# A two-block transformer program on one core: input projections taken in pairs at the front of two mixers, other PSUM banks for some early attention scores, other places for some weight splits and a table load, and waits on fewer events

### What does this kernel compute?

```python
def first_block(x, ...):
    h = x
    for layer in range(DEPTH):
        h = h + 0.5 * swiglu(rms_norm(h, norm_ffn[layer, 0]), ...)
        hn = rms_norm(h, norm_mix[layer])
        h = h + (pool_fox_mixer(hn, ...) if layer % 2 == 0 else mla_mixer(hn, ...))
        h = h + 0.5 * swiglu(rms_norm(h, norm_ffn[layer, 1]), ...)
    return rms_norm(h, norm_final)

def blocked_attention(q, k, v, scale, chunk, log_decay=None):
    ...
        logits = jnp.einsum('bqhd,bkhd->bhqk', q_blk, k).astype(jnp.float32)
        if log_decay is not None:
            logits = logits + (args[2][..., None] - fk[:, :, None, :])
        ...
        p = jax.nn.softmax(logits, axis=-1)
        return jnp.einsum('bhqk,bkhd->bqhd', p.astype(v.dtype), v)
...
def mlstm_mixer(h, w_in, b_if, g_head, w_out):
    proj = h @ w_in
    q, k, v, ig, fg, og = jnp.split(proj, [...], axis=-1)
    ...
    h_out = num / jnp.maximum(jnp.abs(den), jnp.exp(-m_t))[..., None]
    h_out = rmsnorm(h_out, g_head).reshape(B, T, H * M_DV)
    return (h_out * jax.nn.sigmoid(og)) @ w_out
```

### What does the change do?

The first two projection units of `fox` and of `mlstm` are taken together: for each pair of input chunks up to the fourth TensorE works for both units, and then finishes one unit and the other (`tlin_two`). The scores of units 2 and 3 of `fox` go to banks `A[2]` and `A[3]`, and those of unit 2 of `mla` to `A[1]`, so these units wait for no earlier exponentials; `bank_free` gives the wait of the others, and `values` has a wait of its own where it writes a bank that held scores. In `mla` heads 1 and 3 are copied out of PSUM by ScalarE instead of VectorE, the splits of five weight tiles move to other places in the orders of ScalarE and VectorE, and a dummy exponential (ahead of which the table of the exponential is loaded) moves from the middle of `mla` to the end of `ffn2`. In `mlstm` the heads start when all projections but the last have been evacuated, and the last is waited for by head 1; `w_out` first works on banks `A[0]` and `A[1]` for four chunks, then waits for the gated heads, then does the rest; and in `measure` VectorE waits for the sums of squares three operations later. Left out of the diff below: `diagonal`, `exponents` and `maxima` take their bank from `score_bank` instead of `G[n % 2]`, and `w_out` gets the parameter `early_at=1`.

```diff
@@ -553,6 +553,21 @@
...
+        def score_bank(name, n):
+            if name == "fox" and n in (2, 3):
+                return A[n]
+            if name == "mla" and n == 2:
+                return A[1]
+            return G[n % 2]
+        def bank_free(name, n):
+            extra = {"fox": (2, 3), "mla": (2,)}.get(name, ())
+            if n < 2 or n in extra:
+                return 0
+            return BASE[name] + (n - 3 if n - 2 in extra else n - 1)
@@ -577,7 +592,7 @@
...
-            return i < 4 or i % 2 == 0
+            return i % 2 == 0
@@ -951,7 +966,36 @@
...
-            def tlin(name, entry, firsts):
+            def tlin_two(name, entries):
+                banks, views = [], []
+                for tile, u, _, _ in entries:
+                    t, q = T0[name] + tile, tl[0]
+                    tl[0] += 1
+                    if q >= 4:
+                        pe.wait_ge(tlin_out, q - 3)
+                    pe.wait_ge(lo_done[u], n_of[t, u])
+                    banks.append(TB[q % 4][:, 0:S])
+                    views.append(half_views(t, u)[1:])
+                def chunks(k, part):
+                    sh, sl = views[k]
+                    for i in part:
+                        wait_chunk(name, i)
+                        c = CHUNKS[i]
+                        last = mm3(banks[k], sh[:, c, :], sl[:, c, :], xh[:, c, :], xl[:, c, :], i == 0, i == KC - 1)
+                    return last
+                for part in ((0, 1), (2, 3)):
+                    if part[0]:
+                        turn_stream(name, 1)
+                    for k in range(2):
+                        chunks(k, part)
+                for k in range(2):
+                    chunks(k, range(4, KC)).then_inc(used[entries[k][1]], 1)
+            def tlin(name, entry):
                 tile, u, _, _ = entry
@@ -961,10 +1005,6 @@
...
                 for i, c in enumerate(CHUNKS):
-                    if firsts:
-                        if i == 2:
-                            turn_stream(name, 1)
-                        wait_chunk(name, i)
                     last = mm3(TB[q % 4][:, 0:S], sh[:, c, :], sl[:, c, :], xh[:, c, :], xl[:, c, :], i == 0, i == KC - 1)
...
@@ -1042,7 +1082,7 @@
...
                             part(i, q)
-                        if i == 1:
+                        if i == early_at:
                             early()
...
@@ -1096,6 +1136,8 @@
...
                     pe.wait_ge(unit_n, BASE[name] + n - 1)
+                if score_bank(name, n + 1) is A[n % 2]:
+                    pe.wait_ge(unit_e, BASE[name] + n + 2)
                 for l in range(4 // (t + 1)):
@@ -1107,27 +1149,27 @@
...
                 t, heads = unit_of(name, n)
-                if n >= 2:
-                    pe.wait_ge(unit_e, BASE[name] + n - 1)
+                if bank_free(name, n):
+                    pe.wait_ge(unit_e, bank_free(name, n))
                 w = (t + 1) * P
...
                     q, k = pairs(h_)
-                    mm(G[n % 2][:, l * w:(l + 1) * w], q[:, t * P:(t + 1) * P], k[:, 0:w], start=l == 0, stop=False)
-                diagonal(n, mask, t).then_inc(unit_s, 1)
+                    mm(score_bank(name, n)[:, l * w:(l + 1) * w], q[:, t * P:(t + 1) * P], k[:, 0:w], start=l == 0, stop=False)
+                diagonal(name, n, mask, t).then_inc(unit_s, 1)
...
                 t, heads = unit_of(name, n)
-                if n >= 2:
-                    pe.wait_ge(unit_e, BASE[name] + n - 1)
+                if bank_free(name, n):
+                    pe.wait_ge(unit_e, bank_free(name, n))
                 w = (t + 1) * P
                 for l, h_ in enumerate(heads):
-                    o = G[n % 2][:, l * w:(l + 1) * w]
+                    o = score_bank(name, n)[:, l * w:(l + 1) * w]
                     mm(o, pick_r[:, h_:h_ + 1].to_broadcast([P, P]), rows_of[:, 0:w], start=l == 0, stop=False)
...
                     mm3(o, qh[:, at], ql[:, at], kh[:, 0:w], kl[:, 0:w], False, False)
-                diagonal(n, mask, t).then_inc(unit_s, 1)
+                diagonal(name, n, mask, t).then_inc(unit_s, 1)
@@ -1153,10 +1195,10 @@
...
                 pe.wait_ge(gain_ready, 3)
-                for i, e in enumerate(TLIN["fox"]):
-                    tlin("fox", e, i == 0)
-                    if i == 1:
-                        turn_factor(1)
+                tlin_two("fox", TLIN["fox"][:2])
+                turn_factor(1)
+                for e in TLIN["fox"][2:]:
+                    tlin("fox", e)
                 small_sums("fox_f", A[3])
@@ -1305,11 +1347,13 @@
...
                 logf = mls["logf"]
-                order = [0, 1, 2, 3, 4, 5, 6, 9, 7, 8] + list(range(10, len(by_tile)))
+                order = [1, 2, 3, 4, 5, 6, 9, 7, 8] + list(range(10, len(by_tile)))
                 for i in order:
                     _, _, what, e = by_tile[i]
-                    if what == "t":
-                        tlin("mlstm", e, i == 0)
+                    if i == 1:
+                        tlin_two("mlstm", [by_tile[0][3], e])
+                    elif what == "t":
+                        tlin("mlstm", e)
                     else:
@@ -1335,7 +1379,7 @@
...
                 pe.wait_ge(event("ml_top_lo"), 1)
-                pe.wait_ge(tlin_out, tl[0])
+                pe.wait_ge(tlin_out, tl[0] - 1)
@@ -1351,6 +1395,8 @@
...
                             pe.wait_ge(w_done, i - 1)
+                        if i == 1:
+                            pe.wait_ge(tlin_out, tl[0])
                         q, k = mls["q"][:, i // 2, :], (mls["k"], k_odd)[i % 2][:, i // 2, :]
@@ -1367,8 +1413,8 @@
...
                 pe.wait_ge(o_out, ML_H)
-                pe.wait_ge(event("ml_mix"), 4)
-                w_out("mlstm", lambda: turn_half(1))
+                w_out("mlstm", between=lambda: turn_half(1), early=lambda: pe.wait_ge(event("ml_mix"), 4), first=(0, 1),
+                      early_at=3)
@@ -1681,6 +1727,8 @@
...
                 sigmoid(FFN_BLOCKS - 1)
+                if name == "ffn2":
+                    A_(zinv[:, 0:1], rstd[:, 0:1], ACT.Exp)
                 if name in AFTER:
...
@@ -1814,6 +1862,7 @@
...
+                prep("mla", 2, (0,))
                 for t in range(NT):
@@ -1823,19 +1872,16 @@
...
                            accum_out=mla["ss"][:, t, i:i + 1]).then_inc(event("row_sq"), 1)
-                    if t:
-                        prep("mla", 2, (0,))
                     for c in range(3):
...
                            ).then_inc(event("mla_c_hi"), 1)
+                prep("mla", 2, (1,))
+                prep("mla", 3, (1,))
                 for t in range(NT):
...
                 last.then_inc(event("mla_rope_in"), 1)
-                A_(zinv[:, 0:1], rstd[:, 0:1], ACT.Exp)
-                prep("mla", 2, (1,))
-                prep("mla", 3, (1,))
                 act.wait_ge(event("mla_rq"), 1)
@@ -1850,8 +1896,6 @@
...
                         A_(v, src[:, :, NOPE:], ACT.Copy, scale=r).then_inc(event("mla_b_out"), 1)
-                    if q == 3:
-                        prep("mla", 2, (2,))
@@ -1861,21 +1905,24 @@
...
-                for n in range(-2, UNITS["mla"]):
-                    if 0 <= n + 1 < UNITS["mla"]:
+                heads_out(0, 4)
+                for n in range(-1, UNITS["mla"]):
+                    if n + 1 < UNITS["mla"]:
                         exponents("mla", n + 1)
-                    heads_out(*MLA_TURNS(n))
+                    heads_out(*MLA_TURNS(-2 if n == -1 else n))
                     if n >= 0:
                         turned_out("mla", n)
+                    if n == 0:
+                        prep("mla", 2, (2,))
                     if n == 1:
                         prep("mla", 3, (2,))
+                    if n == 3:
+                        prep("mla", 4, (0,))
                     if n == 4:
-                        prep("mla", 4, (0,))
+                        prep("mla", 5, (0,))
                     if n == 6:
-                        prep("mla", 5, (0,))
-                    if n == 8:
                         prep("mla", 4, (1,))
-                    if n == 9:
+                    if n == 7:
                         prep("mla", 5, (1,))
...
@@ -2556,17 +2603,17 @@
...
                         divide("mla", n - 1, mla["o"])
-                    if n == 0:
+                    if n == 1:
                         prep("mla", 2, (2,))
...
                         prep("mla", 3, (2,))
+                    if n == 4:
+                        prep("mla", 4, (0,))
                     if n == 5:
-                        prep("mla", 4, (0,))
+                        prep("mla", 5, (0,))
                     if n == 7:
-                        prep("mla", 5, (0,))
-                    if n == 9:
                         prep("mla", 4, (1,))
-                    if n == 10:
+                    if n == 8:
                         prep("mla", 5, (1,))
@@ -2654,10 +2701,11 @@
...
```

(15 more changed lines are left out.)

### What did one profiled run look like?

One profiled execution on the slowest core, in us unless ns is written; L12 is line 12 of the kernel. 1 busy time (PEld: TensorE's weight loads), 2 busy tenths in 40 slices (PEclk: granted clock), 3 DMA queues, 4 the chain that ended last, 5 costly groups with the idle time before them and its releaser, 6 DMA issues. The chain is left out here.

```text
span 2010.3 us, 26043 instructions
## 1 busy us (share of the span) xinstructions
PE 1977.8 (98%) x9818; PEld 1654.8 (82%) x9818; DVE 1200.9 (60%) x1811; ACT 1015.8 (51%) x1579; POOL 68.7 (3%) x77
## 2 busy tenths in 40 slices
PE   7999999999999999999999999999999999999999
PEld 6888988888888888888888898888888888888887
DVE  5555656556655566555755565655576556776554
ACT  5444555445554665444544446544475445555442
POOL 1000300000000000000000000000010000300000
PEclk9999999999999999999999999999999999999999
DMA  9555335554655426554555434555457553206550
GB/s 333 197 184 187 135 120 198 184 183 150 206 182 178 148 64 220 188 188 168 186 184 183 159 126 147 189 188 188 168 182 237 186 190 113 77 22 210 188 188 21
DMA packets 239961, 338.91 MB, mean 169 GB/s; under 512 B 5535, under 2 KB 205390, under 8 KB 239742
## 3 DMA queue, kind: packets, MB, share of 16 engines
q1 hardware_dynamic: 239182, 336.16, 49.6%
q0 software_dynamic: 496, 1.23, 0.2%
q10 hardware_dynamic: 192, 0.30, 0.0%
HBM read 336.61 MB, written 1.05 MB: 168 GB/s over the span
## 5 line engine op out<-in xcount | busy, mean ns | idle before, releaser
L491 DVE TENSOR_TENSOR wl<-raw,wh 128x1024 fp32r<-128x1024 f32 x557 | 658.8, 1221 | 131.6 <-ACT wh L482 130.4
L482 ACT ACTIVATE wh<-raw 128x1024 fp32r<-128x1024 f32 x557 | 565.7, 1057 | 151.1 <-PE A L497 110.0
L495 PE MATMUL G<-wh,xh 128*128 128x512 f32 (+1 forms) x816 | 323.8, 397 | 4.0 <-DVE wl L491 3.9
L497 PE MATMUL G<-wh,xl 128*128 128x512 f32 (+1 forms) x816 | 319.2, 391 | 0.0
L496 PE MATMUL G<-wl,xh 128*128 128x512 f32 (+1 forms) x816 | 318.3, 390 | 0.0
L495 PE MATMUL X<-wh,xh 128*128 128x512 f32 x672 | 265.7, 395 | 0.3 <-DVE wl L491 0.3
L497 PE MATMUL X<-wh,xl 128*128 128x512 f32 x672 | 262.7, 391 | 0.0
L496 PE MATMUL X<-wl,xh 128*128 128x512 f32 x672 | 261.8, 390 | 0.0
L495 PEld LDWEIGHTS G<-wh,xh 128*128 128x128 f32 x816 | 153.8, 189 | 35.4 <-issue 4.3
L497 PEld LDWEIGHTS G<-wh,xl 128*128 128x128 f32 x816 | 153.7, 188 | 32.7
L496 PEld LDWEIGHTS G<-wl,xh 128*128 128x128 f32 x816 | 154.0, 189 | 30.6
(11 more groups left out here) (443 smaller groups left out, 2710.4 us busy)
## 6 DMA issues: line engine op xcount, KB each, us to landing
raw<-in_ffn_w_in SPq DMA_DIRECT2D x88, 1024.0 KB, 6.3
raw<-in_ffn_w_down SPq DMA_DIRECT2D x44, 1024.0 KB, 6.3
raw<-in_ffn_w_out SPq DMA_DIRECT2D x44, 1024.0 KB, 6.9
raw<-in_ffn_w_gate SPq DMA_DIRECT2D x43, 1024.0 KB, 5.5
raw<-in_ffn_w_up SPq DMA_DIRECT2D x43, 1024.0 KB, 7.5
raw<-in_a_w_in SPq DMA_DIRECT2D x12, 1024.0 KB, 6.1
raw<-in_ab_w_in SPq DMA_DIRECT2D x8, 1024.0 KB, 6.9
raw<-in_kv_w SPq DMA_DIRECT2D x6, 1024.0 KB, 6.9
```

The source lines that it names most:

```text
L482: nc.scalar.activation(hi, r, ACT.Copy).then_inc(hi_done[u], 1)
L491: nc.vector.tensor_tensor(lo, r, hi.bitcast(F32), ALU.subtract).then_inc(lo_done[u], 1)
L495: nc.tensor.matmul(o, sh, rh, start=start, stop=False)
L497: return nc.tensor.matmul(o, sl, rh, start=False, stop=stop)
```

### What were the times without the change?

| | |
|---|---|
| median of 3 runs | 2011.64 us (2010.91 to 2012.83) |
| profiled execution: its own time / its span | 2012.08 us / 2010.3 us |
| granted TensorE clock, mean | 0.999 |
| TensorE matmul busy (PE) | 1977.8 us, 98% of the span, 9818 instructions |
| VectorE busy (DVE) | 1200.9 us, 60% |
| ScalarE busy (ACT) | 1015.8 us, 51% |
| one weight split on ScalarE / on VectorE, mean | 1057 ns / 1221 ns |

### Did it help?

Run time stayed within half a per cent, down by 0.49%.

| | before | after |
|---|---|---|
| median | 2011.56 us (2010.91 to 2012.83, 5 runs) | 2001.72 us (2001.28 to 2003.86, 5 runs) |
| profiled execution: span | 2010.3 us | 2000.1 us |
| TensorE busy | 1977.8 us | 1973.4 us |

The changed kernel is 9.8 us faster: the ratio is 0.9951, with a 95% interval from 0.994 to 0.9962. The forecast was 5.6 us, with a range that ended at 2003.4 us.

A forecast was written before the change was run, and what follows sets the result against it. TensorE, busy 98% of the span, was taken as the bound; idle waits of 6.0 us, 7.0 us with mla's attention loop, nearer 8 us with restarts, were cut to about 5.6 us: 2006.0 us, between 2003.4 and 2010.0.

The forecast's parts named there:

- The idle sum: TensorE's idle waits in fox, mla and mlstm: 6.0 us, or 7.0 us in all with the attention loop of mla.
- the two fronts: At the fronts of fox and mlstm, TensorE loses 1.3 us on VectorE's chunk splits; paired units have twice the matmuls to fill that.
- before the heads: Before the first head of mlstm, TensorE loses 1.0 us for the last projection's evacuation, which head 1 now waits for instead.
- the output projection of `mlstm`: It loses 1.2 us on the gated heads; it can now begin on two banks earlier, not before the first head's split.
- two places in the latents of `mla`: In mla, 0.7 us and 0.9 us are lost while weight splits and a table load stand in front of TensorE's needs.
- the scores of `fox`: Scores of units 2 and 4 of fox lose 0.9 us on the exponentials; other banks remove that wait.
- the attention loop of `mla`: Scores of unit 2 lose 0.42 us, the last transposes 0.54 us; the free bank and earlier splits should mostly close both.
- the first head's split: In mlstm, the split that the output projection still cannot begin before, even when starting earlier on two banks.
- the restarts of TensorE: Each wait also costs a little restart that the idle column does not show, making the full sum nearer 8 us.
- parts of the chains stay: Counted against the gain: ScalarE and VectorE do the same work; mlstm's first split still gates its projection; about 5.6 us kept.
- a TensorE that is 1 us ahead meets the next producer sooner: Counted against the gain of nearly 8 us: TensorE arrives earlier at the next producer; about 5.6 us kept.
- The strongest way to end slower: Moved splits, about 1.1 us each, and ffn2's table load delay activations TensorE needs: about 2016 us; chance of slower 0.06.

### Why the change gave 9.8 us and the prediction only 5.6

**The main cause of the outcome.** TensorE sets the time, and of the fourteen waits that the profile lists for it in three mixers four are left, one of them at a place that was not in the list. Nearly all of what the other waits had cost came back, and that is more than the idle time that the list shows. In `fox`, `mla` and `mlstm` together the time fell by 9.93 us: 7.00 us of it was time in which the profile draws TensorE idle, and 2.93 us was time in which it draws TensorE busy, with the same matmuls. The longer `ffn2` took 0.20 us back, which leaves 9.7 us. The medians fell by 9.8 us, and the two profiled spans by 10.2 us, of which 0.4 us fell in `nsa`, whose code is the same.

**Which waits: right. The idle sum: right, in part by luck.** The prediction listed waits at the two fronts, before the heads and the output projection of `mlstm`, at two places in the latents of `mla`, in the scores of `fox` and in the attention loop of `mla`, and summed their idle columns to 7.0 us. The idle time that went was 7.00 us. So close a match is luck, for the terms are not exact. At the output projection 0.5 us of the 1.2 us stayed, for the evacuation of the last head and not for the first head's split that the prediction named; at the turn of the first half of the heads of `mlstm` the idle time grew by 0.34 us; and small waits that were not in the sum went and made up for both.

**What a wait costs beyond the idle column: mis-sized.** The prediction gave about 1 us for the restarts of TensorE after all these waits; the runs showed 2.93 us. In a stream a 512-column matmul starts every 0.23 us and is drawn 0.39 to 0.40 us long in the profile, so the first 0.17 us of a stall lie under the end of the matmul before; and after a stall the second matmul starts 0.34 us after the first, 0.11 us later than in the stream. At the wait before the second latents of `mla` this makes 1.02 us of loss out of 0.74 us of idle time. Putting a table load back in front of one evacuation made a wait with 1.10 us in the idle column and `mla` 1.36 us longer. At these two places 0.26 to 0.28 us is to be added to the idle time. With only the banks changed, two waits in the scores of `fox` gave 1.34 us for 0.91 us, 0.2 us more for each; with only the fronts changed, `fox` gave 1.14 us for 0.78 us (0.63 us in the list, the rest in pauses too short for it), 0.36 us more. Over the ten waits fewer, the 2.93 us make 0.29 us each. The Trainium skill, "Perfetto Trace Analysis", section "Tensor Engine Instruction (MATMUL, LD_WEIGHTS)", says that TensorE's recorded end is estimated from the size of the instruction and not observed; the fall of the busy column by 2.93 us with the same matmuls agrees. The Trainium skill, "TensorE: Matmul & The Clock Gate", section "Step-by-step: what each phase is for", says that in a stream the drain of one matmul overlaps the fill of the next; the 0.23 us between starts beside the 0.39 us of each agrees.

**The part that was to be lost again: wrong, but for one place.** The prediction cut some 8 us to 5.6 because "parts of the chains stay" and "a TensorE that is 1 us ahead meets the next producer sooner". Of these 2.4 us the runs showed little. With only the fronts changed (the first two projection units taken together), `fox` was 1.14 and `mlstm` 1.12 us shorter, and every later wait of those mixers kept its length (0.9 us on the exponentials, 1.2 and 1.0 us in `mlstm`). The producers of these waits work on what TensorE made before, so they moved ahead with it. With only the later part of `mlstm` changed, one wait did as the prediction said: TensorE came to the turn of the first half of the heads 1.64 us earlier and VectorE had them ready only 1.30 us earlier, so 0.34 us was lost again there; the mixer was still 2.44 us shorter. The four parts of the change, each put in alone (the pairs at the fronts, the other banks, the new order in `mla`, the later part of `mlstm`), sum to 10.25 us, against 9.93 us together. The one overlap between them is in `mla`: the new order on ScalarE and VectorE removed the wait of the third unit's scores by itself, so the other bank, which brought 0.64 us alone, added 0.33 us. Which of the moved items removed that wait was not tried.

**The table load and the splits as a danger: no.** The strongest way to end slower was that the moved splits and the table load stand ahead of activations that TensorE needs. At the end of `ffn2` the load cost 0.2 us. In its old place it cost more: put back there, it made `mla` 1.36 us longer. With three weight splits put back in front of the second latents, and the table load left where the change has it, `mla` was 1.08 us longer and only the wait before the second latents returned. So at the latents the two moves remove different waits, and neither does the work of the other.

### What carries over to other kernels?

Where one engine is busy nearly all the time, price a wait by the starts of its instructions, against the spacing of the stream, and not by the idle column: here it was the idle time plus 0.2 to 0.4 us. Before cutting a gain because the next wait may swallow it, ask what that wait's producer itself waits for; where the producer follows the same engine, it moves along, and here the gains of separate places added up. Two changes overlapped only where both removed the same wait, and a later wait took something back only at one place, where its producer came forward by less than TensorE did.

### What was not expected of the hardware?

A table load on ScalarE took 1.28 us in its trace line, with a dummy exponential of 0.20 us behind it. Put back in the middle of `mla`, the two made the next evacuation of latents start 1.57 us later, counted from the start of `mla`, and the mixer 1.36 us longer. At the end of `ffn2`, where ScalarE had waited 1.99 us for TensorE before the change, the same load cost the kernel 0.2 us.
